# Latent attention heads mixed in pairs, with features on partitions, and maps divided by their row sums before they are transposed

### What does this kernel compute?

```python
s = jnp.einsum('bqhd,bkhd->bhqk', qi, k).astype(jnp.float32) * scale
s = jnp.where(kpos[None, :] <= qpos[:, None], s, NEG_INF)
p = jax.nn.softmax(s, axis=-1).astype(v.dtype)
return jnp.einsum('bhqk,bkhd->bqhd', p, v)
```

### Which lines change?

The mix of the latent heads is done by `pair_mix` after the second head of each pair, the function of the dilated heads. `head_mix`, `pair_features`, `head_sum` and `pair_otok` go. VectorE divides each head's map by its row sums (`head_norm`: one reciprocal, four multiplies over 1280 columns in all) before it is turned; it stands at the head of VectorE's list for head h, ahead of `ada_out(10+h)`, and for head 0 ahead of `ada_acc(11)`. TensorE's turn waits for the divided map. The turned map of an odd head now goes to its own tiles, as the even head's is kept until the pair mix: `PT_low` or `PT_high` and `PT_rest`, laid over keys and constants that are no longer read.

```diff
+        PT_low, PT_high, PT_rest = region("PT_low", 17, [P, 1024]), region("PT_high", 22, [P, 1024]), region("PT_rest", 43.5, [P, 256])
+
+        def turned_map(h, at_, w):
+            if h % 2 and h < 8:
+                return PT_rest[:, at_ - 1024:at_ - 1024 + w] if at_ >= 1024 else (PT_high if h == 7 else PT_low)[:, at_:at_ + w]
+            return PT_pair[h % 2][:, at_:at_ + w]
...
             def head_turn(h, banks):
-                pe.wait_ge(*(at("exp", h) if h < 8 else at("norm", h)))
+                pe.wait_ge(*at("norm", h))
...
-            def head_mix(h, *free):
...
             def pair_mix(p):
 
                 pe.wait_ge(*at("vtok", 2 * p))
-                pe.wait_ge(*at("out_lo", p - 1))
+                pe.wait_ge(*(at("out_lo", p - 1) if p else at("head", ("kn", 3))))
                 for j, b in ((0, 0), (1, 1), (3, 1), (2, 2)):
                     pe.wait_ge(*at("turned", 2 * p + 1, b))
                     src, w = KAT[j][2], S - P * j
                     for e in range(2):
-                        ins = pe.matmul(ps[64 * e:64 * e + 64, 5, P * j:S], vtok[:, j, 64 * e:64 * e + 64], PT_pair[e][:, src:src + w], start=(j == 0), stop=(j == 2))
+                        ins = pe.matmul(ps[64 * e:64 * e + 64, 5, P * j:S], vtok[:, j, 64 * e:64 * e + 64], turned_map(2 * p + e, src, w), start=(j == 0), stop=(j == 2))
...
             for h in range(8):
                 z_half(h + 2, 0, 6, ("moved", ("z", h + 1)) if h < 7 else ("tile", ("z", 8)))
-                if h % 2 == 0 and h:
-                    pair_features(h // 2 - 1)
...
-                head_mix(h, *([("head", ("kn", 3))] if h == 0 else []))
+                if h % 2:
+                    pair_mix(h // 2)
+                else:
+                    pe.wait_ge(*at("turned", h, 2))
                 ada_sums(11 + h, 3, 0)
...
             z_half(10, 1, 6)
-            pair_features(3)
...
             def head_turned(h):
-                if h == 9:
+                if h >= 2 and h != 9:
+                    act.wait_ge(*at("pair_mix", h // 2 - 1))
+                if h == 1:
+                    act.wait_ge(*at("scores", 1))
+                elif h == 7:
+                    act.wait_ge(*at("scores", 6))
+                    act.wait_ge(*at("r", "z"))
+                elif h == 9:
                     act.wait_ge(*at("roped", ("z", 7)))
...
             def pair_out(p):
-                act.wait_ge(*(at("pair_features", p) if p < 4 else at("pair_mix", p)))
+                act.wait_ge(*at("pair_mix", p))
...
+            def head_norm(h):
+
+                st, maps = stat[h % 2], E[h % 2]
                 dve.wait_ge(*at("exp", h))
+                dve.reciprocal(st[:, 12:16], st[:, 8:12]).then_inc(*inc("row_r", "row_r", h))
+                dve.wait_ge(*at("row_r", h))
+                for i in Q_ORDER:
+                    w = slice(QAT[i][2], QAT[i][2] + P * (i + 1))
+                    ins = dve.tensor_scalar(maps[:, w], maps[:, w], st[:, 12 + i:13 + i], None, ALU.mult)
+                ins.then_inc(*inc("norm", "norm", h))
...
             head_top(0)
             sine(("z", 1))
+            head_norm(0)
             ada_acc(11)
             for h in range(8):
                 if h:
+                    head_norm(h)
                     ada_out(10 + h, 3, 0)
...
-                head_sum(h)
...
-                if h % 2:
-                    pair_otok(h // 2)
```

More of the change, by code:

```diff
@@ L267, in build @@
         rows, rows_4 = region("rows", 41.5, [P, 16 * 64], F32R), region("rows_4", 24, [P, 9 * 32], F32R)
-        otok1, newton = region("otok1", 8, [P, S]), region("newton", 23, [17, S])
+        newton = region("newton", 23, [17, S])
         turn_by = {"q": region("turn_q", 41, [P, P]), "k": region("turn_k", 41.25, [P, P])}
@@ L718, in pair_mix @@
                     for e in range(2):
-                        ins = pe.matmul(ps[64 * e:64 * e + 64, 5, P * j:S], vtok[:, j, 64 * e:64 * e + 64], PT_pair[e][:, src:src + w], start=(j == 0), stop=(j == 2))
+                        ins = pe.matmul(ps[64 * e:64 * e + 64, 5, P * j:S], vtok[:, j, 64 * e:64 * e + 64], turned_map(2 * p + e, src, w), start=(j == 0), stop=(j == 2))
                 ins.then_inc(*inc("mix", "pair_mix", p))
[L722 to L726, removed]
-                ins.then_inc(*inc("features", "pair_features", p))
             def z_half(j, half, b, *free):
@@ L1370, in head_values @@
                 if h:
-                    act.wait_ge(*(at("mix", h - 1) if h <= 8 else at("pair_mix", h // 2 - 1)))
+                    act.wait_ge(*at("pair_mix", h // 2 - 1))
                 act.activation(vtok[:], ps[:, 4, :].rearrange("p (j d) -> p j d", j=4), ACT.Copy).then_inc(*inc("vtok", "vtok", h))
             def head_turned(h):
-                if h == 9:
-                    act.wait_ge(*at("roped", ("z", 7)))
-                elif h >= 10:
-                    act.wait_ge(*at("pair_mix", h // 2 - 1))
-                elif h >= 1:
-                    act.wait_ge(*at("mix", h - 1))
-                out = PT if h < 8 else PT_pair[h % 2]
+                if h >= 2 and h != 9:
+                    act.wait_ge(*at("pair_mix", h // 2 - 1))
+                if h == 1:
[4 more added lines that the diff above has]
+                elif h == 9:
+                    act.wait_ge(*at("roped", ("z", 7)))
                 for b, w, to in ((0, 512, 0), (1, 512, 512), (2, 256, 1024)):
                     act.wait_ge(*at("turn", h, b))
-                    act.activation(out[:, to:to + w], ps[:, (3, 4, 3)[b], 0:w], ACT.Copy).then_inc(*inc("turned", "turned", h, b))
+                    act.activation(turned_map(h, to, w), ps[:, (3, 4, 3)[b], 0:w], ACT.Copy).then_inc(*inc("turned", "turned", h, b))
             def pair_exp(p, step):
@@ L2042, in pair_norm @@
                     ins.then_inc(*inc("norm", "norm", 2 * p + e))
-            def head_sum(h):
+            def head_norm(h):
+                st, maps = stat[h % 2], E[h % 2]
                 dve.wait_ge(*at("exp", h))
-                if h >= 4:
-                    dve.wait_ge(*at("otok", h // 2 - 2))
-                dve.reciprocal(row_r(h // 2).rearrange("p (i e) -> p e i", e=2)[:, h % 2, :], stat[h % 2][:, 8:12]).then_inc(*inc("row_r", "row_r", h))
-            def pair_otok(p):
-                dve.wait_ge(*at("mix", 2 * p + 1))
-                dve.wait_ge(*at("row_r", 2 * p + 1))
-                dve.wait_ge(*(at("pair_features", p - 1) if p else at("k_pe")))
-                dve.tensor_tensor(otok1[:].rearrange("p (g d) -> p g d", d=64), ps[:, 5, :].rearrange("p (g d) -> p g d", d=64),
-                                  row_r(p).unsqueeze(2).broadcast_to([P, 8, 64]), ALU.mult).then_inc(*inc("otok", "otok", p))
+                dve.reciprocal(st[:, 12:16], st[:, 8:12]).then_inc(*inc("row_r", "row_r", h))
[4 more added lines that the diff above has]
+                ins.then_inc(*inc("norm", "norm", h))
             def pair_out(p):
```

2 lines of the change are left out of this document (removed).

### What does the profiler show before the change?

How to read it: one execution, slowest core, us unless ns; L and a number is a source line. 1 busy time by engine, 2 the same in 40 slices (tenths; PEclk the granted TensorE clock), 3 DMA queues, 4 the chain that set the end, 5 groups by cost and what they waited for, 6 DMA issues and landing times.

```text
span 2576.9 us, 27632 instructions
## 1 busy us (share of the span) xinstructions
PE 2530.8 (98%) x11505; PEld 2052.2 (80%) x11505; DVE 1243.1 (48%) x1773; ACT 953.3 (37%) x1296; POOL 173.8 (7%) x172
## 2 busy tenths in 40 slices
PE   8989999999999999999999999999999999999998
PEld 5668778888888888878788888888888777888886
DVE  6677666654343333355743333433333466533333
ACT  5456544443232222335532222322222355422221
POOL 1121000000001110000011100011100000011100
PEclk9999999999999999999999999999999999999999
DMA  7333123333322222322232223222222322222231
GB/s 291 140 107 135 50 81 106 126 113 100 113 98 98 98 98 98 121 93 66 82 102 96 97 98 115 98 98 98 99 98 98 123 73 83 93 93 94 96 115 65
DMA packets 41390, 267.20 MB, mean 104 GB/s; under 512 B 5449, under 2 KB 5833, under 8 KB 11698
## 3 DMA queue, kind: packets, MB, share of 16 engines
q1 hardware_dynamic: 37440, 256.92, 29.1%
q0 software_dynamic: 2576, 7.10, 0.8%
q10 hardware_dynamic: 1250, 1.42, 0.2%
HBM read 262.78 MB, written 4.21 MB: 104 GB/s over the span
## 4 chain that ended last, share of the span: by engine, by line
PE 95%; DVE 3%; issue 1%; ACT 1%; DMA 0%; SPq 0%; DVEq 0%; ACTq 0%
PE ps L412 29%; PE ps L414 29%; PE ps L413 29%; PE ps L965 1%; PE ps L691 1%; PE ps L708 1%; PE ps L650 1%; PE ps L999 1%; DVE wlo L1655 0%; PE ps L580 0%; PE ps L664 0%; PE ps L986 0%; DMA early<-ada_in 0%; PE ps L582 0%; PE ps L581 0%
## 5 line engine op out<-in xcount | busy, mean ns | idle before, releaser
L1655 DVE TENSOR_TENSOR wlo<-raw,whi 128x2048 fp32r<-128x2048 f32 x213 | 488.1, 2292 | 1066.6 <-ACT whi L1137 1066.5
L412 PE MATMUL ps<-ahi,whi 128*128 128x512 f32 x2272 | 895.9, 394 | 1.3 <-ACT tmp L1321 1.3
L414 PE MATMUL ps<-alo,whi 128*128 128x512 f32 x2272 | 885.5, 390 | 0.0
L413 PE MATMUL ps<-ahi,wlo 128*128 128x512 f32 x2272 | 884.8, 389 | 0.0
L1137 ACT ACTIVATE whi<-raw 128x2048 fp32r<-128x2048 f32 x213 | 407.8, 1914 | 884.9 <-PE ps L414 882.6
L412 PEld LDWEIGHTS ps<-ahi,whi 128*128 128x128 f32 x2272 | 427.1, 188 | 94.8 <-issue 7.4
L414 PEld LDWEIGHTS ps<-alo,whi 128*128 128x128 f32 x2272 | 426.7, 188 | 90.0
L413 PEld LDWEIGHTS ps<-ahi,wlo 128*128 128x128 f32 x2272 | 427.1, 188 | 88.9 <-issue 2.6
L412 PE MATMUL ps<-hhi,whi 128*128 128x512 f32 x1008 | 393.1, 390 | 3.3 <-DVE hhi L2295 3.3
L413 PE MATMUL ps<-hhi,wlo 128*128 128x512 f32 x1008 | 392.2, 389 | 0.0
L414 PE MATMUL ps<-hlo,whi 128*128 128x512 f32 x880 | 342.3, 389 | 0.0
(11 more groups left out here) (389 smaller groups left out, 1717.0 us busy)
## 6 DMA issues: line engine op xcount, KB each, us to landing
raw<-wstream SPq DMA_DIRECT2D x221, 1024.0 KB, 4.8
raw<-wstream SPq DMA_DIRECT2D x24, 512.0 KB, 5.1
early<-ada_in SPq DMA_DIRECT2D x8, 1024.0 KB, 20.5
strip<-bias_strips POOLq DMA_DIRECT2D x16, 256.0 KB, 3.9
x<-x_in SPq DMA_DIRECT2D x2, 1024.0 KB, 6.6
bias_strips<-bias_by_distance POOLq DMA_DIRECT2D x1, 2048.0 KB, 16.6
y_out<-x SPq DMA_DIRECT2D x3, 512.0 KB, 2.7
bd<-lru_in ACTq DMA_DIRECT2D x2, 256.0 KB, 3.4
```

Of the source, the lines that this page charges most:

```text
L412: pe.matmul(out, wh, rhi, start=start, stop=False)
L413: pe.matmul(out, wl, rhi, start=False, stop=False)
L414: return pe.matmul(out, wh, rlo, start=False, stop=stop)
L1655: dve.tensor_tensor(lo_of(u)[:], raw[r][:], hi_of(u)[:].bitcast(F32), ALU.subtract).then_inc(*inc("lo_dve", "lo", u))
```

### What were the times without the change?

| | us |
|---|---|
| median of 3 runs | 2580.55 (2578.91 to 2582.14) |
| the profiled execution | 2578.19 |
| its span | 2576.9 |
| TensorE busy | 2530.8 (98%) |
| VectorE busy | 1243.1 (48%) |
| ScalarE busy | 953.3 (37%) |
| GpSimd busy | 173.8 (7%) |

### What was expected?

TensorE was taken to bound the kernel, holding 95% of the chain of waits. The turns' delays summed to +4.7 us, the clock added 1.2: +5.9 us, set on the median 2586.4 us, range 2579 to 2591.

### Faster or slower?

Change in run time: +0.36%.

The changed kernel takes 2589.8 us in the median of 5 runs (2588.41 to 2592.1), the kernel before 2580.55 (5 runs, 2578.9 to 2582.14). The ratio is 1.0036, with 95% interval 1.0024 to 1.0047: slower by 0.36%, where 2586.4 us (range 2579 to 2591) was forecast. The profiled execution lasted 2590.59 us with a span of 2588.9, which is 12.0 over the span before. The measured time lies at the upper end of the range, beside rival C's 2590 and not beside the forecast.

The account below looks back on a forecast made before the run.

Parts of the forecast that it names:

- rival C: Clock also falls at head 7 (+1.5), stays low longer at head 1 (+1.7), or heads 2, 6 lose: 2590 us, 15%.
- The cover: Even heads' 2.17 us mix hid the chain to odd heads' maps; removed, it comes back as waits at odd heads.
- The pair mix: On TensorE after each pair's second head: 2.31 us, halves side by side; four of them 9.2 us.
- The division: VectorE's head_norm ahead of each turn: reciprocal and four multiplies, 1.49 us added behind exp.
- The collisions: GpSimd's additions delay VectorE's map multiplies at heads 3 and 5: turns at t+9.1 and t+10.0 instead of t+8.6, 1.8 us together.
- t: Start of a head's "turn, bank 2", the last TensorE step on which the next head's exponentials hang.
- The late load: At the start, ada weights land at 164.06 instead of 161.84, since head 0's division delays ada_acc(11)'s slot read.
- The clock: Lower level (1.2 GHz) behind the new 7.1 us wait ahead of head 1: +1.2 us, between 0 and 2.9.
- Its own sign of being wrong: Forecast is wrong if odd heads turn without waits, or head 8's shift isn't that at head 7's turn.
- the forecast case: The whole kernel +5.9 us, at 2586.4 us, with its own spread +4 to +8; given 50%.

Follow-up runs that it names:

- e2_warm: Changed kernel with useless products filling TensorE's waits, seven ahead of head 1's turn and four ahead of head 7's: 2587.89 us.
- e1_cover: Changed kernel with the ten mix products of each even head put back, their result overwritten by the pair mix: 2587.37 us.
- e5_no_norm: Changed kernel without the division of the latent maps by their row sums, the turn waiting for exp again: 2578.33 us.
- e4_pool_late: Changed kernel with GpSimd's additions for z 2 to 7 held until the head's map is divided: 2588.11 us.
- e3_norm0_late: Changed kernel with head 0's division behind ada_acc(11) instead of ahead of it: 2588.57 us.
- e6_pipe: Changed kernel with the division done by row blocks, each behind its own exponential: 2588.99 us.
- e12_before_top1: Kernel before, without the change, with top(1) and the sine product moved ahead of ada_acc(12) on VectorE: 2582.79 us.
- e7_top1_first: Changed kernel with top(1) ahead of ada_acc(12) on VectorE: 2587.16 us.
- e9_diag: Changed kernel with maps left undivided; the turn multiplies by a diagonal of 1/row sum instead of transposing: 2593.54 us.

### Why was the prediction right, and where its size was off?

Starts of the turns, by the prediction's list. The loop shift takes off the 2.21 us by which head 0's turn was late; the last column but one takes off the clock, 2.13 us from head 2 on and 2.85 more behind head 7, as e2_warm measured it.

| step | before | after | loop shift | without clock | forecast |
|---|---|---|---|---|---|
| turn 1 | 169.82 | 175.13 | +3.10 | +3.1 | +3.5 |
| turn 2 | 182.96 | 190.28 | +5.11 | +3.0 | +3.2 |
| turn 3 | 195.29 | 202.96 | +5.46 | +3.3 | +3.6 |
| turn 4 | 208.41 | 215.98 | +5.36 | +3.2 | +3.2 |
| turn 5 | 220.75 | 229.31 | +6.35 | +4.2 | +4.5 |
| turn 6 | 233.88 | 242.34 | +6.25 | +4.1 | +4.2 |
| turn 7 | 246.46 | 255.47 | +6.80 | +4.7 | +4.9 |
| end | 2576.9 | 2588.9 | +9.8 | +4.8 | +4.7 |

- *The cover.* Right. Waits at the odd heads of 6.8, 2.4 (1.39 + 0.97), 3.0 (2.01 + 0.96) and 3.5 us, forecast 7.1, 2.6, 3.5 and 3.7; none at the even ones. e1_cover shows the cause, and e5_no_norm the same for the chain without the division: head 1's wait alone is then 3.60 us.
- *Where TensorE waits.* Not foreseen: 0.97 us of the wait of heads 3 and 5 falls ahead of the z half (L415, for ScalarE's last read of the bank), not ahead of the turn. TensorE comes earlier to all of ScalarE's results, not to the maps alone. It changes nothing in the sum, since the turn is set by VectorE.
- *The pair mix* at 2.31 us: as in the earlier trace rows. An even head wins 0.1 us, forecast 0.29, the step from the scale product to the mix being 0.1 longer.
- *The division* at 1.49 us: 1.49 where GpSimd is clear. The collisions: turn 3 at t+9.07 (forecast 9.1), turn 5 at t+9.72 (10.0). e4_pool_late shows that they are the cause. The forecast let head 3's addition end at t+7.85, though the row it names ends at 194.60 = t+8.01; it ended at t+7.87. At head 5 the addition ended at t+8.93 and the map was divided 0.67 us behind it, forecast t+9.05 and 0.8. GpSimd's multiply, which ran until 0.38 us into head 5's division, is not in the forecast. The two collisions add up to 1.9 us in its own numbers, not 1.8.
- *The late load:* 165.87 is 1.8 us later than before (161.84, with the start's 2.21 taken off), forecast 2.2. The distance from the slot's last read is as reckoned. e3_norm0_late takes these 1.8 us off.
- *The clock.* This is the term that was mis-sized: 4.98 us instead of 1.2. Two causes. Behind head 1 the lower level lasted some 4.5 us into the work, where in the earlier trace rows it was 3.1, and the turn itself, which the forecast counted as few instructions, cost 0.8 us of the 2.13 (1.62 us to the next step instead of 0.79). And it came a second time, behind head 7's 3.53 us, which was rival C's mechanism, there priced at +1.5 and given 15%; it cost 2.85. The wait of 3.41 us in the earlier trace rows was the nearest case, and head 7's forecast 3.7 was longer: by the prediction's own rows the clock should have been charged twice.
- *Its own sign of being wrong.* The forecast named a shift at head 8 that isn't that at head 7's turn as a sign that it is wrong. This sign came: head 8's turn shifted by 285.10 - 273.02 - 2.21 = 9.87 us, head 7's by 6.80. Of the 3.07 us between them 2.85 are the clock behind head 7. In e1_cover, e2_warm and e6_pipe, where the clock stayed up, turn 7 to the dilated scores took 9.94 us.

So the direction, the four waits and the loop without the clock are the forecast's, by its mechanism. That the time lies in the range is owed to rival C, which the range was drawn to hold: +9.25 us by the medians is outside the forecast case's own spread of +4 to +8. Of C's three parts two came, the clock at head 7 and more of it at head 1; the even heads lost nothing beyond their cover.

The sum then: +4.8 for the loop without the clock (forecast +4.7), +5.0 for the clock (+1.2), and +2.2 in the profiled execution from ahead of the loop. There the clock of 148 to 153 us was 0.66, and 1.00 in the kernel before and in e1_cover, whose code is the changed kernel's up to that point. In e12_before_top1, whose code is that of the kernel before up to there, it was 0.66 too, and head 0 turned at 158.59. So it belongs to the execution. By the medians the difference is 9.25 us; 9.8 is the loop's in one execution of each kernel, and the rest is within the scatter of the runs.

Why the low level comes in some executions and not in others is open. In e6_pipe head 7 waited 2.67 us and kept the full clock; in e2_warm and e3_norm0_late 2.01 us ahead of head 5 lost it, which in the changed kernel did not. Nor is the price fixed: behind head 7's wait of 3.51, 3.66 and 3.54 us in e3_norm0_late, e4_pool_late and e7_top1_first the dilated scores came after 11.58, 11.53 and 11.46 us, a loss of 1.5 to 1.6 us and not of 2.85. The 4.98 us are thus what this execution paid; others of the same kernel may have paid less. The Trainium skill (TensorE: Matmul & The Clock Gate, its Part 1) calls the number of matmuls at the lower clock variable from run to run, speaking of a kernel's start; these runs agree, there and in the loop.

### What carries over to other kernels?

Work that is taken off the bounding engine is won only where that engine's next input is there earlier: reckon for each head, or tile, when the input is ready and when the engine comes, and treat the work between as cover for the chain behind it. Here 9.9 us came off TensorE, the chain got 1.5 us longer in its place, and the loop lost 4.8 us and as much again by the clock. Charge the clock at each new wait as long as one behind which the trace shows the lower level, and judge a saving of 0.1% by a distance within the trace, since the start of this kernel alone moved by 5 us between executions.

### What did the runs show of the hardware?

- A 128x128 float32 multiply on VectorE, 0.28 us alone, takes 0.90 and 1.33 us beside GpSimd's 512-column operations of 1.8 and 1.3 us (e9_diag): it ends 0.1 us behind GpSimd's in both cases.
- A float32 product of a 128x128 block is two instructions, 0.21 us of TensorE's time (1.70 us for eight in e9_diag, 217.06 to the next step), a transpose of the same block one, 0.10 us (0.80 for eight in the kernel before, 208.41 to the next step at 209.21).
- Useless products of 512 columns kept the clock at 2.4 GHz behind both turns and bought 5 us of faster work there, with the turns within 0.03 us of where they were, since they stood in place of waits (e2_warm).
- Behind a wait of 6.8 us the lower level cost 2.13 us, behind one of 3.53 us 2.85. At the shorter one the clock fell 0.8 us before TensorE had work again, at the longer one 2.3 us before, so less of the lower level was left to slow the work (both read from stretches of 1 us).
